# Order of the first pass's opening loads and stores, and the start of the feed-forward weight casts, in a hybrid decoder block on eight cores

## The edit

In the block at ("g", 1, 1, 1) SyncE's issue order becomes: rows 4 and 5, store of tile 0, rows 6 and 7, store of tile 1. It was rows 4 to 7, then both stores. The eight slices of feed-forward weight casts go out at tiles 3 to 10 in place of 2 to 9. The number of transfers, their sizes and all waits are as they were.

```diff
@@ pool_body @@
-                    if 2 <= t < 10:
-                        kc, h = t - 2, lab[2]
+                    if 3 <= t < 11:
+                        kc, h = t - 3, lab[2]
                         rows = slice((2 * kc + h) * 176, (2 * kc + h + 1) * 176)
                         self.load(pool, 12 + 3 * kc + h, us[rows, :], self.w_up[rows, :])
                         if h == 1:
...
@@ sp_body @@
                 elif lab == ("g", 1, 1, 1):
                     sp.wait_ge(s_xn, 4)
                     sp.wait_ge(s_gen, gi[lab])
-                    for k in range(4, 8):
-                        load_x(k)
                     for t2 in range(2):
+                        load_x(4 + 2 * t2)
+                        load_x(5 + 2 * t2)
                         eng.dma_start(out=self.hT_scr[:, :, t2 * TT:(t2 + 1) * TT], in_=hTs[t2][:]).then_inc(s_h[t2], 16)
```

## The computation

```python
h = rmsnorm(x, norm_mix[l])
proj = h @ w_in[l]
(rq, rk, rv, rg, nq, kcr, vcr, ksl, vsl, kwn, vwn, ngate,
 ga, gb) = jnp.split(proj, split_at, axis=-1)
y_a = retention(rq..., rk..., rv..., rg, ret_gn_g[l]) @ w_ret_o[l]
y_b = nsa(nq, kcr, vcr, ksl, vsl, kwn, vwn, ngate, ...) @ w_nsa_o[l]
merged = jax.nn.sigmoid(ga) * y_a + jax.nn.sigmoid(gb) * y_b
x = x + merged @ w_out[l]
x = x + conv_ffn(rmsnorm(x, norm_ffn[l]), w_up[l], conv_w[l], conv_b[l], w_down[l])
```

## The kernel as it stood

| what | value |
|---|---|
| time before, median of 3 runs | 2429.57 us (2418.69 to 2430.5) |
| the profiled execution, its own time | 2417.4 us |
| its span on the slowest core (core 1) | 2415.9 us |
| spans of the 8 cores | 2412.1 to 2415.9 us |
| PE busy | 2352.6 us (97%) |
| DVE, ACT, POOL busy | 57%, 55%, 15% |
| hardware queue, software queue (share of 16 DMA engines' span) | 24.9%, 12.4% |

### Its profile

One profiled execution on the slowest core, in us unless ns is written; L12 is line 12 of the kernel. 1 busy time (PEld: TensorE's weight loads), 2 busy tenths in 40 slices (PEclk: granted clock), 3 DMA queues, 4 the chain that ended last, 5 costly groups with the idle time before them and its releaser, 6 DMA issues. The chain is left out here.

```text
span 2415.9 us, 60872 instructions; the slowest of 8 cores (2412.1 to 2415.9 us)
## 1 busy us (share of the span) xinstructions
PE 2352.6 (97%) x20984; PEld 1742.1 (72%) x20984; DVE 1382.7 (57%) x3109; ACT 1323.8 (55%) x3151; POOL 371.7 (15%) x539
## 2 busy tenths in 40 slices
PE   6999999999999899999999999999999999999998
PEld 4778777778878666766667666777777777777776
DVE  2445445445444566676766665666666655555565
ACT  3445445445444777777777774444444444444444
POOL 1112112111111222222323231000000000000000
PEclk9999999999999999999999999999999999999999
DMA  9955655736428423223222227511111111111110
GB/s 183 173 113 92 108 114 90 111 93 103 93 74 207 124 69 104 86 89 98 63 87 66 81 72 243 168 45 45 45 45 50 49 45 45 45 45 45 44 45 36
DMA packets 189851, 213.38 MB, mean 88 GB/s; under 512 B 113968, under 2 KB 159152, under 8 KB 185552
## 3 DMA queue, kind: packets, MB, share of 16 engines
q1 hardware_dynamic: 185872, 171.63, 24.9%
q0 software_dynamic: 3680, 37.87, 12.4%
HBM read 182.28 MB, written 82.35 MB: 110 GB/s over the span
## 5 line engine op out<-in xcount | busy, mean ns | idle before, releaser
L1568 ACT ACTIVATE s_pe<-psf 128x512 bf16<-128x512 f32 x824 | 442.4, 601 | 123.8 <-PE psf L1474 81.7
L1929 PE MATMUL psf<-s_wdn,s_uT 128*128 128x512 bf16 x1408 | 306.5, 379 | 0.0
L1951 ACT COPY psf<-s_halo 128x2 f32<-128x2 f32 x308 | 50.2, 163 | 376.0 <-PE psf L1917 373.2
L1929 PEld LDWEIGHTS psf<-s_wdn,s_uT 128*128 128x128 bf16 x1408 | 137.7, 98 | 162.7
L1998 DVE SCALAR_TENSOR_TENSOR s_t<-psf,s_cw,s_t 128x256 f32<-128x256 f32 x352 | 169.5, 481 | 88.0 <-ACT s_t L1954 85.0
L1961 ACT ACTIVATE s_ge<-s_t,s_cb 128x256 f32<-128x256 f32 x352 | 178.7, 508 | 54.1 <-DVE s_t L1999 53.1
L1999 DVE SCALAR_TENSOR_TENSOR s_t<-psf,s_cw,s_t 128x256 f32<-128x256 f32 x352 | 170.3, 484 | 37.8 <-DVE s_t L1998 1.4
L1954 ACT ACTIVATE s_t<-psf,s_cw 128x256 f32<-128x256 f32 x352 | 169.1, 480 | 0.5
L1489 PEld LDWEIGHTS bank<-s_VS,s_pe 128*128 128x128 bf16 x2176 | 123.2, 97 | 60.3 <-issue 4.7
L1722 POOL TENSOR_TENSOR s_ONS<-s_ONS,s_ft 128x256 f32<-128x256 f32 x128 | 97.3, 760 | 383.6 <-DVE s_ft L1675 383.6
L2006 DVE TENSOR_TENSOR s_uT<-s_ge,psf 128x256 bf16<-128x256 f32 x352 | 144.7, 411 | 7.6 <-ACT s_ge L1961 7.1
(11 more groups left out here) (297 smaller groups left out, 4886.6 us busy)
## 6 DMA issues: line engine op xcount, KB each, us to landing
s_xt<-x SPq DMA_DIRECT2D x32, 512.0 KB, 3.4
x_scr<-s_xt SPq DMA_DIRECT2D x32, 512.0 KB, 4.0
wup_scr<-w_up POOLq DMA_DIRECT2D x16, 704.0 KB, 13.9
s_X<-x SPq DMA_DIRECT2D x16, 512.0 KB, 21.4
s_late<-x SPq DMA_DIRECT2D x16, 512.0 KB, 21.2
ma_scr<-s_maT SPq DMA_DIRECT2D x16, 512.0 KB, 15.7
s_maTN<-ma_scr SPq DMA_DIRECT2D x32, 256.0 KB, 4.5
s_WO<-x_scr SPq DMA_DIRECT2D x16, 512.0 KB, 6.5
```

Of the source, the lines that this page charges most:

```text
L1568: eng.activation(out=pe_[(p - 1) % 7][:], in_=scb[(p - 1) % 3][:, :], func=AF.Exp, scale=0.125).then_inc(s_exp, 1)
L1929: ins = eng.matmul(pd[:, :], lhsT=uT[:, fc, sub * 128:(sub + 1) * 128], rhs=wdn[:, fc, half * 512:(half + 1) * 512], start=(fc == 0), stop ...
```

## Forecast, written ahead of the run

It took full DMA engines to bound the first 100 us and TensorE the rest; 0 to 2 us from the store and 0 to 1 us from the casts made about 1 us off 2429.57 us, yet it expected 2426 us, range 2415 to 2437 us.

## Measured

New time over old: 1.0025, so close to no change.

The changed kernel took 2428.95 us in the median of its runs, the kernel before 2423.0 us beside it. The ratio is 1.0025 (95% interval 1.0014 to 1.0036): slower by about 6 us. Runs disturbed by a lower clock on one die are left out of the ratio.

The account below looks back on a forecast made before the run.

Parts of the forecast that it names:

- the sum: Whole pass: 0 to 2 us less from the store, 0 to 1 us from the casts, nothing lost; about 1 us off.
- the expected 2426 us: Whole pass: time expected because the spread of earlier runs, 2418.69 to 2430.5 us, is larger than the effect.
- in the middle there is room: Tile 10: the later casts add the same traffic there, and a DMA share of 0.62 leaves room for it.
- nothing lost: Whole pass: no time entered as a cost of the change, beside gains of 0 to 2 and 0 to 1 us.
- The way in which it could go wrong: Tile 10: added casts collide with compression weight loads, delaying row blocks or stores; 15 us, 2443 us; slower by over 0.5%: 0.05.
- The wait that the earlier store of tile 0 should remove: Opening, core 6: tile 2's refill copy sat 3.1 us behind tile 0's store; that wait goes, saving 0 to 2 us.
- one of the worst: Opening: core 6, with the 3.1 us copy wait, was called one of the worst cores; the slowest showed no such wait.
- The gain from GpSimd: Around 100 us: later casts free GpSimd of work behind which one small operation took 1.10 us; saves under 1 us.
- The step that nothing behind 100 us could be shortened: Behind 100 us: TensorE sets the pace, so whatever the change moves there can hardly shorten the pass.

## Looking back

### Why the prediction was wrong

The measured 2428.95 us lies in the range given, 2415 to 2437 us, but the sum said about 1 us faster and the kernel became 0.25% slower (ratio 1.0025, interval 1.0014 to 1.0036). That the range holds the time is no merit of the reasoning: it is 22 us wide, and so holds both the gain that was argued and the loss that came. Nor does the expected 2426 us follow from the sum, which gives about 2428.6 us (1 us off 2429.57).

**The main cause.** Begun a tile later, the feed-forward casts end at tile 10, where the casts of the compression weights already stood, and a tile ahead of the query weights' cast. On four of eight cores the store of the merged tile (`maT`, the retention's output times its gate) landed 46.4 to 48.0 us after its issue, against 17 us before. Its buffer is single and is wanted again after about 36 us: VectorE waited 10.1 to 11.7 us and TensorE 6.7 to 8.3 us. With the casts alone later the kernel took 2427.56 us and showed the same wait; with the store order alone it took 2417.7 us and showed none. With a second buffer for the merged tile and all else as in the change, the store was as late (35.9 to 51.2 us) and the kernel took 2417.44 us. So the loss is that wait, and it runs through that buffer. The queues of core 5 show how the store is held. From 476 to 500 us they moved about one packet of SyncE's for each packet of the casts, and the casts' are some 30 times as large: the casts moved 2.68 MB in 145 packets and SyncE's transfers 0.08 MB in 144, against 0.69 and 1.96 MB before.

**The step that failed: "in the middle there is room" for the same traffic at tile 10.** By this step the sum entered "nothing lost" for the casts' new place. The room was read from a mean DMA share of 0.62 over 170 to 400 us. Tile 10 begins behind 400 us, and was not in that stretch; it was filled already by two casts of 1024 KB, whose slower one took 23.7 us. Three of 704 KB ahead of them made that 41.8 us. The stretch to read was the tile that receives the work, and what had to be compared was the landing of each store (17 us) with the time until its buffer is written again (36 us): 19 us of slack against 2112 KB more of casts and one more cast of 1024 KB behind.

**What more the runs showed of it.** The two groups of casts in one tile are not enough: placed so in the kernel before, a tile earlier and with no cast in the next tile, they held the store 31.8 to 37.5 us, TensorE did not wait and the ratio was 0.9997. With the query weights' cast sent in the next tile as well, the store took up to 46.4 us and the ratio was 1.0029. With one of the compression casts moved out of the tile the store took 21.2 to 25.4 us.

**The way in which it could go wrong was named, with too large a size, and left out of the sum.** Casts at tile 10 that collide with the compression weights' and delay "row blocks or stores" were priced at 15 us and given 5% for a loss over 0.5%. The mechanism was right; the delayed transfer was a store, and the slowest core's span is 9.4 us longer than before. The ratio shows about 6 us: the executions of the kernel before beside it lie mostly at 2418 to 2420 us, but three at 2427.5 to 2430.5 us. Of core 5's lag, 1.26 us was there before tile 10, 7.9 us is the wait, and the 2.1 us that are left go with a granted clock of 0.72 in the 12 us that follow; 1.8 us came back later.

**The wait that the earlier store of tile 0 should remove was read rightly; what it is worth stays open.** ScalarE's refill of the turned tile 2 no longer waits for that store (1.7 to 3.1 us on four cores before, none after), and TensorE had no wait behind it, so the traces show no gain. The wait also comes and goes: with this order and these feed-forward casts as before, and only later casts moved, it was on no core in one profiled kernel and on two in another. And core 6, which had the longest wait and was called one of the worst, ended at 2412.7 us, among the earliest. But runs with the new order alone gave a ratio of 0.9976 (0.9959 to 0.9993). The kernel before had a core above 2424 us in 10 of the 22 executions beside them, the new order in none of 9. If that is its effect, the gain is larger than the 0 to 2 us of the sum. No late execution of the kernel before was profiled, so where its time goes is not known.

**The gain from GpSimd was not there.** One small operation of 1.10 us was put down to the casts issued ahead of it, and 0 to 1 us were entered for the casts. With them gone it took 1.11 us.

The step that nothing behind 100 us could be shortened held: on core 1 the DMA share from 112 to 134 us fell from 0.72 to 0.13, and TensorE, busy for 21.50 of those 22 us before, could give back only 0.5 us.

The Trainium skill, "DMA: Bandwidth & Descriptors", section "Issuing engines are not separate DMA queues", says that transfers begun by the sync, scalar or gpsimd engine all run on the same 16 DMA engines and interleave. By that rule GpSimd's casts can slow SyncE's stores, and the trace agrees: the store of the turned tile, 512 KB, took 39.7 us on core 5 behind the casts of tile 10 and 4.8 us a tile later. The trace adds that the sharing was far from even in bytes (2.68 against 0.08 MB).

### What to carry to other kernels

Before moving background transfers, read the stretch that receives them, not the one that they leave, and list all that is issued there and in the tile behind it; a mean share over a pass hides the full tile. For each store out of a single buffer compare its landing with the time until the buffer is written again: that slack is the budget. If the slack is small, a second buffer takes the stall away even when the pile-up stays, and moving one transfer out of a pile can build the next: moving the query weights' cast on alone gave a stall of 15.7 us two tiles later. Look at the bytes per packet of both queues too: here stores of about 0.6 KB a packet stood beside casts of about 18 KB a packet, and moved one packet for each of theirs.

### What the runs showed that was not expected

- A stall on some cores is paid in every execution. Each of the changed kernel's 15 executions behind the ratio had cores at 2411 to 2417 us and cores at 2424 us and more, and not the same ones each time, and the kernel's time is that of the late ones: 2425.8 to 2430.1 us.
- The kernel before has late cores too, only not always. In 20 of its 49 executions behind the ratios of the experiments one to three cores ended at 2423 to 2433 us, and the time was 2426 to 2434 us; in most of the others it was 2414 to 2420 us. With the new order of the stores and no pile-up (the order alone, every later cast moved, a second buffer, one compression cast moved: 30 executions) no core ended above 2419.3 us. What makes these cores late is not in any trace. The change so costs about 9 us against an execution of the kernel before without late cores (2427.4 us in the median of the 15, against 2418 to 2420), and about 6 us against all of them together.
- The edge is sharp. With one buffer, landings of up to 37.7 us cost TensorE nothing, 39.1 us cost 0.6 us at most, 43.6 to 43.8 us cost 3.9 to 4.2 us, and 45.9 to 48.0 us cost 6.2 to 8.3 us. What sets the two groups apart is whether the pile's last cast is still under way when the next tile's cast is issued. Four profiled kernels have this pattern: the changed one, the casts alone, two buffers, and the pattern moved a tile earlier, 32 cores together. On 15 of the 16 cores with a landing of 43.6 us or more, the second compression cast landed at most 0.8 us before the query weights' cast was issued, or after it. On all 16 with a landing of up to 39.1 us it landed at least 1.1 us before. Core 0 of the changed kernel is the exception, with 2.6 us between them and a landing of 46.4 us.
- SyncE itself was held: its issue of `maT`'s store lasted 27.35 us on core 5 after, against 10.68 us before. With two buffers it lasted 24.1 to 30.6 us on the eight cores and cost TensorE nothing.
